# Eight conditioning blocks of the second layer worked off inside the prompt's sparse attention, and the attention's 32 heads run as one pipeline

## The chip, the cores and the metric

The kernel runs on one core of a Trainium2 chip. The metric is the device time of one execution in microseconds (us), the median of several runs. A core has five engines that run side by side and meet at semaphores: PE (matmul; its loads of stationary operands are listed apart as PEld), DVE (vector), ACT (scalar), POOL and SP. Each of them can issue DMA transfers, which move data between the device's memory and the core's on-chip memory. PE writes its results into eight banks of 2 KB per partition, `bank[0]` to `bank[7]`.

## The reference

One inference step of a two-layer decoder for a prompt of 512 tokens and 8 sample tokens with the same weights. Layer 1 has a retention mixer, layer 2 a sparse attention: an indexer scores the keys, and each query attends to its 128 best keys.

```python
def sparse_attend(q, qi, wi, q_pos, k_all, v_all, ki_all, topk):
    ...
    _, idx = lax.top_k(score, topk)
    ...
    logits = jnp.einsum('bqngd,bqknd->bqngk', qg, k_sel).astype(F32) * (DSA_HEAD_DIM ** -0.5)
    logits = jnp.where(valid[:, :, None, None, :], logits, -jnp.inf)
    p = jax.nn.softmax(logits, axis=-1).astype(v_sel.dtype)
    o = jnp.einsum('bqngk,bqknd->bqngd', p, v_sel)
...
def block(x, c, l, mixer, w_mod, b_mod, ln1_g, ln1_b, ln2_g, ln2_b,
          w_router, b_router, w_gate, w_up, w_down):
    mod = (jax.nn.silu(c) @ w_mod[l] + b_mod[l])[:, None, :]
    sh1, sc1, g1, sh2, sc2, g2 = jnp.split(mod, 6, axis=-1)
    y, st = mixer(x * (1 + sc1) + sh1)
    x = layer_norm(ALPHA * x + g1 * y, ln1_g[l], ln1_b[l])
    f = grouped_moe(x * (1 + sc2) + sh2, w_router, b_router, w_gate[l], w_up[l], w_down[l])
    x = layer_norm(ALPHA * x + g2 * f, ln2_g[l], ln2_b[l])
    return x, st
```

The conditioning vector `mod` of a layer has 6 x 1024 values for each of 9 rows (the prompt and the 8 sample tokens). The kernel makes it in 12 blocks of 512 columns, n = 0 to 11: blocks 0 to 3 are the shift and scale ahead of the mixer, 4 and 5 the gate g1, 6 to 9 the shift and scale ahead of the experts, 10 and 11 the gate g2. So the second layer's blocks 0 to 3 are wanted when its mixer begins, and blocks 4 to 11 not before its mixer has ended.

## The kernel before, in words

The 520 tokens are five tiles (`TILES`): four of the prompt (`NT`) with 128 rows, and one with the 8 sample tokens. The order of the instructions on each engine is written by hand, in one function for each engine, and every hand-over is a counting semaphore. The engines are in-order: an instruction that waits holds up all that stands behind it on its engine.

**A conditioning block.** Its weights are two halves of 1 MB (`("mod", 1, n, h)`). SP loads them through a ring of six 1 MB slots, `RING`, in the order of two lists, `seg0` (layer 1) and `seg1` (layer 2); a load waits until the slot's last user has released it. On PE a block is 16 matmuls that make partial sums (`mod_partial`, L760: 8 for each half, each half with its own wait), then, when ACT has copied them out (`take_part`, L1482), two matmuls that add them up and add the bias (L804, L805). ACT copies the result (L1681, L1684) and stores it into a small tensor `mod_d` (L1693). A trace lists each such matmul of 32-bit data as two, so that L804 and L805 read x2 there for one block, and 16 matmuls of L760 are 8 of the program.

**Where the second layer's blocks are now.** `NEXT = (0, 8, 12)`. Blocks 0 to 7 (`next_mods(0, ...)`) stand in layer 1's routing stage, between the retention mixer and the first layer's experts: steps 0 to 2 at its start, steps 3 and 4 between the tiles of the router, steps 5 to 8 behind the router, around the ranking matmuls L1156. Blocks 8 to 11 (`next_mods(1, ...)`) stand right behind layer 1's experts. Their 8 MB are the first of the `HEAD` = 10 loads that SP issues when the last expert's weights have been loaded; the other loads of `seg1` wait until the layer's experts are combined.

**The routing stage of a layer.** PE's router logits go to DVE, which works out the choice of experts in some 50 small steps (L2457 to L2591). In the middle it hands a table `mb` (L2518) to PE, which counts ranks (L1156), and DVE goes on with L2521. From the slots `dest_i` (L2557) POOL scatters the token rows (L2028), SP reads them back (L632), PE turns them (L693), DVE and ACT split them into two parts (L2611, L1741) and the first expert matmul (L1179) starts.

**After layer 1's experts.** POOL stores the last result (L2037) and gathers rows (L2054); ACT, when that store has landed, issues the four loads of scale and shift for the next layer (`scale_shift`, L1418, L1420); DVE folds them into the norm (L2150 to L2153) and then combines the tiles (L2677).

**The prompt's attention.** It runs over 4 query tiles of 8 heads, a head at a time, in a pipeline of steps that begins anew for each tile. In step s PE makes the logits of head s (L1287, t+1 blocks of 128 keys wide for tile t), turns the probabilities of head s - 3 (L693) and multiplies those of head s - 4 with the values (L1306, into `bank[6]` and `bank[7]` by turns). DVE adds the mask and takes the maximum (L2813), scales the last head's probabilities (L2802, L2804), and in the steps of the first three tiles does one round of choosing the keys for the last tile (L2734, L2736). ACT does the exponential (L1891) and copies (L1878, L1884). Ahead of it SP loads the samples' index keys and keys (L606, L610), behind it their values; ACT issues a 2 MB reload of the activations, `X` (L1867), at its start.

## Time and profile before

| | |
|---|---|
| Median of 3 runs | 1984.57 us (1984.02 to 1991.48) |
| Span of the profiled execution | 1988.7 us |
| Busy, share of that span: PE, DVE, ACT, POOL | 83%, 63%, 44%, 5% |
| Chain that ended last: PE, DVE, DMA, issue, ACT | 63%, 12%, 11%, 4%, 4% |
| Second layer's routing stage, from its first DVE step to the first expert matmul | 1595 to 1637 us |
| Layer 1's routing stage, the same | 703 to 752 us |
| Prompt's attention, from its first logits to its last | 1353 to 1431 us |

The profile gives the execution's span and no other time of its own; the span lies 4.1 us (0.2%) above the median. Its times are those of one execution, in us from the span's start. A row of the timeline has the start, the duration, the engine, the line of the kernel, the operation, what it writes and reads, the count, and in brackets how long the engine was idle before it and what ended that. ACTq and SPq are the queues' own instructions, the issue of DMAs. In the table of stretches a pair like "10.54 (x37)" is an engine's busy time and its instructions, PEclk is the clock that PE was granted (1.00 is 2.4 GHz, 0.50 is 1.2 GHz), and the DMA share is that of the core's 16 DMA engines.

### The profile page before, as it was taken

The page shows a single profiled execution, that of the slowest core. Times are in us where ns is not written, and L with a number is a line of the kernel's source. Part 1 is how long each engine was busy: PE and PEld are TensorE (multiplying, and loading weights), DVE is VectorE, ACT ScalarE, POOL GpSimd, SP SyncE. Part 2 cuts the span into 40 slices and gives each one's busy share as a digit, 9 for nine tenths or more (in the row PEclk, how much of TensorE's full clock was granted, in tenths as well). Part 3 has the DMA queues.
Part 4 walks back from the last instruction along what each step waited for, and adds up shares of the span by engine and source line. Part 5 has one row for each costly group of instructions (what it writes and reads, how often), then busy time and mean ns, then how long its engine had stood idle before and what let it go on. Part 6 is the DMA issues. An engine that isn't in the chain of part 4 may idle for free.

```text
span 1988.7 us, 22572 instructions
## 1 busy us (share of the span) xinstructions
PE 1660.3 (83%) x7575; PEld 1157.7 (58%) x7575; DVE 1247.2 (63%) x1843; ACT 881.6 (44%) x1052; POOL 99.7 (5%) x149
## 2 busy tenths in 40 slices
PE   4989999899899849999995679896888829999980
PEld 1655466664667517878870546554536618878760
DVE  3341754437445467898984623787425878988867
ACT  1232432333331326888862322323522228888751
POOL 0000100001000020000001000001000010000001
PEclk8999999999999868999996589996967759999995
DMA  9658942238133779999988122114002349999963
GB/s 323 255 213 302 324 149 86 73 128 295 64 140 129 255 260 351 390 391 392 394 319 314 67 83 67 43 38 155 1 22 97 128 163 389 391 392 393 391 238 127
DMA packets 199840, 434.11 MB, mean 218 GB/s; under 512 B 15905, under 2 KB 20017, under 8 KB 198726
## 3 DMA queue, kind: packets, MB, share of 16 engines
q1 hardware_dynamic: 174338, 339.04, 47.7%
q0 software_dynamic: 18384, 73.10, 9.6%
q10 hardware_dynamic: 7036, 20.93, 3.0%
q8 instruction: 45, 0.74, 0.1%
q14 instruction: 37, 0.30, 0.0%
HBM read 378.84 MB, written 66.78 MB: 224 GB/s over the span
## 4 chain that ended last, share of the span: by engine, by line
PE 63%; DVE 12%; DMA 11%; issue 4%; ACT 4%; DVEq 4%; POOL 1%; ACTq 0%; SPq 0%; POOLq 0%
PE bank L709 23%; PE bank L1179 19%; PE bank L693 5%; DMA RING<-in_w_gate 2%; DMA RING<-in_w_up 2%; ACT WH L1726 2%; PE bank L731 2%; PE bank L760 2%; DMA RING<-in_w_mod 1%; PE bank L1104 1%; DVE WL L2602 1%; DMA RING<-in_w_in_ret 1%; DMA RING<-in_w_in_dsa 1%; PE bank L700 1%; DVE RINGR L2104 1%
## 5 line engine op out<-in xcount | busy, mean ns | idle before, releaser
L2602 DVE TENSOR_TENSOR WL<-RING,WH 128x2048 fp32r<-128x2048 f32 x192 | 435.9, 2289 | 61.5 <-ACT WH L1726 61.0
L709 PE MATMUL bank<-RINGR,HTH 128*128 128x512 f32 (+3 forms) x1264 | 410.8, 409 | 9.1 <-DVE RINGR L2104 9.1
L1726 ACT ACTIVATE WH<-RING 128x2048 fp32r<-128x2048 f32 x192 | 364.9, 1916 | 118.6 <-PE bank L1179 104.0
L709 PEld LDWEIGHTS bank<-RINGR,HTH 128*128 128x128 f32 (+1 forms) x1264 | 231.8, 193 | 100.8 <-issue 35.2
L709 PE MATMUL bank<-RINGR,HTL 128*128 128x512 f32 (+3 forms) x632 | 252.6, 401 | 0.0
L2104 DVE TENSOR_TENSOR RINGR<-RING,RINGR 128x2048 fp32r<-128x2048 f32 (+1 forms) x48 | 106.1, 2211 | 194.1 <-PE bank L731 142.1
L693 PE MATMUL bank<-cst,M 128*128 128x128 f32 (+3 forms) x697 | 112.6, 292 | 137.5 <-DMA M<-h_d 54.4
L1179 PE MATMUL bank<-WH,HGH 128*128 128x512 f32 x512 | 204.5, 399 | 5.7 <-DVE HGL L2611 5.7
L1179 PE MATMUL bank<-WH,HGL 128*128 128x512 f32 x512 | 201.4, 393 | 0.0
L1179 PE MATMUL bank<-WL,HGH 128*128 128x512 f32 x512 | 201.3, 393 | 0.0
L693 PEld LDWEIGHTS bank<-cst,M 128*128 128x128 f32 (+3 forms) x697 | 88.1, 156 | 185.9 <-DMA M<-h_d 55.4
L1472 ACT ACTIVATE RINGR<-RING 128x2048 fp32r<-128x2048 f32 (+1 forms) x48 | 88.5, 1850 | 133.5 <-DMA RING<-in_w_out_ret 44.6
L709 PEld LDWEIGHTS bank<-RINGR,HTL 128*128 128x128 f32 (+1 forms) x632 | 121.4, 192 | 32.1
L1179 PE MATMUL bank<-WH,ATH 128*128 128x512 f32 x256 | 102.9, 402 | 15.6 <-DVE ATL L2627 15.6
L1179 PEld LDWEIGHTS bank<-WH,HGH 128*128 128x128 f32 x512 | 97.3, 190 | 27.2 <-issue 8.3
L1179 PEld LDWEIGHTS bank<-WH,HGL 128*128 128x128 f32 x512 | 97.2, 190 | 20.6
L1179 PEld LDWEIGHTS bank<-WL,HGH 128*128 128x128 f32 x512 | 97.4, 190 | 18.8
L1179 PE MATMUL bank<-WH,ATL 128*128 128x512 f32 x256 | 100.1, 391 | 0.0
L1179 PE MATMUL bank<-WL,ATH 128*128 128x512 f32 x256 | 99.9, 390 | 0.0
L760 PE MATMUL bank<-RING,CT 128*32 128x512 f32 x384 | 62.6, 740 | 28.8 <-DMA RING<-in_w_mod 24.0
L709 PE MATMUL bank<-RINGR,YTH 128*128 128x512 f32 x256 | 81.3, 399 | 1.2 <-ACT M L1644 1.2
L1179 PEld LDWEIGHTS bank<-WH,ATH 128*128 128x128 f32 x256 | 48.1, 188 | 28.0 <-DVE WL L2602 18.9
(334 smaller groups left out, 2244.0 us busy)
## 6 DMA issues: line engine op xcount, KB each, us to landing
RING<-in_w_gate SPq DMA_DIRECT2D x64, 1024.0 KB, 10.3
RING<-in_w_up SPq DMA_DIRECT2D x64, 1024.0 KB, 10.9
RING<-in_w_down SPq DMA_DIRECT2D x64, 1024.0 KB, 10.9
RING<-in_w_mod SPq DMA_DIRECT2D x48, 1024.0 KB, 10.3
RING<-in_w_in_ret SPq DMA_DIRECT2D x24, 1024.0 KB, 5.3
RING<-in_state_ret SPq DMA_DIRECT2D x16, 1024.0 KB, 7.4
out_ret_sample<-RING POOLq DMA_DIRECT2D x16, 1024.0 KB, 7.0
h_d<-y_d POOLq DMA_DIRECT2D x8, 1536.0 KB, 6.8
```

The lines of the kernel that those rows point to most:

```text
L693: last = pe.transpose(d_, s_, ident[0:r, 0:r])
L700: last = pe.matmul(out, lhs[:, k, :], w[:, k, :], start=start and k == 0, stop=stop and k == K - 1)
L709: last = pe.matmul(out, x_[:, c, :], w_[:, c, :], start=start and c == n == 0, stop=stop and c == 3 and n == 2)
L731: last = pe.matmul(bk[32 * c:32 * c + DEC, :], x_[:, 4 * key[-1] + c, :], w[:, c, :], start=first, stop=final)
L760: last = pe.matmul(out[32 * c:32 * c + 32, :], CT[:, 4 * h + c, :], w[:, c, :], start=h == 0, stop=h == 1)
L1104: last = pe.matmul(bank[6 + j][:, :], KN[:, c, (2 * hh + j) * P:(2 * hh + j + 1) * P], vv, start=True, stop=True)
L1179: done = pe.matmul(out, x_[:, c, :], w_[:, u % SPLIT, c, :], start=start and c == n == 0, stop=stop and c == 3 and n == 2)
L1472: act.activation(hi(key, 4, w), slot(key, 4, w), ACT.Copy).then_inc(S("w_hi"), 1)
L1726: act.activation(WH[:, u % SPLIT, :, :], raw(u % RAW), ACT.Copy).then_inc(S("hi_rdy"), 1)
L2104: TT(lo(key, 4, w), slot(key, 4, w), hi(key, 4, w).bitcast(F32), ALU.subtract).then_inc(S("w_lo"), 1)
L2602: TT(WL[:, u % SPLIT, :, :], raw(u % RAW), WH[:, u % SPLIT, :, :].bitcast(F32), ALU.subtract)\
```

## The change

`NEXT` becomes (0, 4, 12). Blocks 0 to 3 stay in layer 1's routing stage (steps 0 to 4, where step 4 is now only the sum of block 3); what stood behind the router there and behind the experts is gone. Blocks 4 to 11 go into the prompt's attention, one for each four steps (`MOD_STEP`): the partial sums in the first, ACT's copy in the second, the sum in the third, ACT's result in the fourth and the store in the one after. Their 16 loads stand in `seg1` behind the samples' index keys and keys and ahead of the values, in three of the ring's slots by turns. `HEAD` becomes 3: two loads of 160 KB and one of 1 MB, all of the next mixer's weights. The attention's 32 heads become one run of steps, without a new beginning at each query tile, and since the blocks take `bank[7]`, all heads put their result into `bank[6]`. The bias of the second layer is loaded when the first layer's tiles have been combined, and the second layer's gate waits for all of its blocks.

```diff
-        NEXT, NEXT_AT = (0, 8, 12), EARLY + len(LATE)
+        NEXT, NEXT_AT = (0, 4, 12), EARLY + len(LATE)
+        MOD_STEP = 4
...
+        others = seg1.at
+        for i, (n, h) in enumerate((n, h) for n in range(NEXT[1], NEXT[2]) for h in range(2)):
+            seg1.at = others + i % 3
+            seg1.add(("mod", 1, n, h), [("mod_pp", 2 * (NEXT_AT + n) + h + 1)])
+        seg1.at = others
         for h in range(2):
             seg1.add(("vpg", h), [("s_pv", KVH)])
...
-        HEAD = 2 * (NEXT[2] - NEXT[1]) + 2
+        HEAD = 3
...
+        HEADS = NT * QH
+        PV = bank[6][:, 0:P]
...
+            def last_mods(s):
+
+                i, part = divmod(s, MOD_STEP)
+                n = NEXT[1] + i
+                if n < NEXT[2] and part == 0:
+                    if i:
+
+                        pe.wait_ge(S("mod_ev"), NEXT_AT + n)
+                    mod_partial(1, n, bank[7])
+                elif n < NEXT[2] and part == 2:
+                    if i == 0:
+                        pe.wait_ge(S("const_in"), 16 * (N_CONST + 2))
+                    biased_sum(n, LAST_MP[:, n % 2, :], NEXT_B[1], bank[7])
...
                 if m == 1:
-                    next_mods(0, 0, 1, 2)
+                    next_mods(0, 1, 2)
...
-                if l == 0:
-                    next_mods(0, 5, 6, 7)
                 pe.wait_ge(S("out_ev"), TILES * (m + 1))
...
-                if l == 0:
-                    next_mods(0, 8)
                 pe.wait_ge(S("tables"), l + 1)
...
-            next_mods(1, *range(NEXT[1], NEXT[2] + 1))
-            pe.wait_ge(S("mod_ev"), NEXT_AT + NEXT[2])
             modulated(2)
...
+            def pv(a):
+                t, h = divmod(a, QH)
+                pe.wait_ge(S("pt_ev"), a + 1)
+                if a:
+                    pe.wait_ge(S("ot_ev"), a)
...
+            for s in range(HEADS + LAG + 1):
+                if s < HEADS:
+                    logits(s)
+                if LAG <= s < HEADS + LAG:
+                    turn_p(s - LAG)
+                if s > LAG:
+                    pv(s - LAG - 1)
+                last_mods(s)
...
+            def last_mods(s):
+
+                i, part = divmod(s, MOD_STEP)
+                n = NEXT[1] + i
+                if n < NEXT[2] and part == 1:
+                    take_part(NEXT_AT + n, LAST_MP[:, n % 2, :], bank[7])
+                elif n < NEXT[2] and part == 3:
+
+                    act.wait_ge(S("next_st"), 16 * n)
+                    take_vectors(n, LAST_ST[:, :], bank[7])
+                elif part == 0 and NEXT[1] < n <= NEXT[2]:
+                    next_store(n - 1, LAST_ST[:, :])
...
             act.dma_start(X[0:DEC, NT, :], x_d[SEQ:TOK, :]).then_inc(S("x_in"), 16)
+            act.wait_ge(S("cmb"), TILES)
+            next_bias(1)
...
             act.wait_ge(S("x_rdy"), 2 * TILES)
+            act.wait_ge(S("next_st"), 16 * NEXT[2])
             gate_norm(2)
```

The names in the rows that follow: `RING` and `CT` are a block's weights and the conditioning inputs, `cst` holds constants, `BC` the second layer's bias, `M` and `rotc` are working memory. In PE's order, from the router's fourth tile to the ranking matmuls of layer 1, before:

```order
L700 MATMUL bank<-wr,HT 128x16 x8
L760 MATMUL bank<-RING,CT 32x512 x8
L804 MATMUL bank<-M,cst 9x512
L805 MATMUL bank<-M,cst 9x512
L693 MATMUL bank<-cst,M 128x8 x8
...
L700 MATMUL bank<-wr,HT 8x16 x8
L760 MATMUL bank<-RING,CT 32x512 x8
L804 MATMUL bank<-M,cst 9x512
L805 MATMUL bank<-M,cst 9x512
L760 MATMUL bank<-RING,CT 32x512 x8
```

And the same place now (line numbers are 8 higher, the sums are L798 and L799):

```order
L708 MATMUL bank<-wr,HT 128x16 x8
L798 MATMUL bank<-M,cst 9x512
L799 MATMUL bank<-M,cst 9x512
L701 MATMUL bank<-cst,M 128x8 x8
...
L708 MATMUL bank<-wr,HT 8x16 x8
```

The partial sums of block 4 between the router's tiles and everything of the blocks behind the router are gone; the sum of block 3 has stayed.

PE's order at the start of the prompt's attention, before (L1287 logits, L693 the turning of probabilities, L1306 probabilities by values):

```order
L693 MATMUL bank<-cst,M 128x8 x2
L1287 MATMUL bank<-M 128x128 x4
L693 MATMUL bank<-cst,M 128x128
L1287 MATMUL bank<-M 128x128
L693 MATMUL bank<-cst,M 128x128
L1306 MATMUL bank<-M 128x128
L1287 MATMUL bank<-M 128x128
```

And now (L1303 logits, L701 turning, L1322 by values, L768 a block's partial sums, L798 and L799 its sum):

```order
L701 MATMUL bank<-cst,M 128x8 x2
L1303 MATMUL bank<-M 128x128
L768 MATMUL bank<-RING,CT 32x512 x8
L1303 MATMUL bank<-M 128x128 x2
L798 MATMUL bank<-LAST_MP,cst 9x512
L799 MATMUL bank<-BC,cst 9x512
L1303 MATMUL bank<-M 128x128
L701 MATMUL bank<-cst,M 128x128
L1303 MATMUL bank<-M 128x128
L701 MATMUL bank<-cst,M 128x128
L1322 MATMUL bank<-M 128x128
L768 MATMUL bank<-RING,CT 32x512 x8
```

Four logits stood in a row; now a block's 16 partial sums stand behind the first of them, its sum behind the third, and the next block's partial sums two heads later.

On SP's queue, between the last load of the samples' keys and the first of their values, now (before, the rows of the cache's keys and values stood there without the middle one):

```order
L618 DMA RING<-in_cache_k 128x256
L598 DMA RING<-in_w_mod 128x4x512 x16
L611 TENSOR_LOAD ptab
L611 ISA x2
L618 ISA
L618 DMA RING<-in_cache_v 128x256
```

All 16 loads of 1 MB have come in between, each with its wait for its slot.

## Rows read from the trace of the kernel before

**Rows 1.** Timeline of DVE, layer 1's routing stage.

```profile
717.03 0.17 DVE L2521 COPY M<-bank 128x16 f32<-128x16 f32 x1 [4.54 <-PE bank L1156]
...
722.63 0.17 DVE L2557 CAST dest_i<-M 128x5 int32<-128x5 f32 x1
```

**Rows 2.** Timeline of DVE, the second layer's routing stage.

```profile
1605.39 0.17 DVE L2521 COPY M<-bank 128x16 f32<-128x16 f32 x1 [0.86 <-PE bank L1156]
...
1610.99 0.17 DVE L2557 CAST dest_i<-M 128x5 int32<-128x5 f32 x1
```

**Rows 3.** Timeline of PE, layer 1's routing stage.

```profile
693.64 3.64 PE L760 MATMUL bank<-RING,CT 128*32 128x512 f32 x16
...
708.30 1.92 PE L760 MATMUL bank<-RING,CT 128*32 128x512 f32 x16 [0.68 <-ACT M L1684]
710.04 1.02 PE L804 MATMUL bank<-M,cst 128*9 128x512 f32 x2
...
751.63 0.79 PE L1179 MATMUL bank<-WH,HGH 128*128 128x512 f32 x1 [1.50 <-DVE HGL L2611]
```

**Rows 4.** Timeline of PE, the second layer's first expert matmul.

```profile
1636.67 0.79 PE L1179 MATMUL bank<-WH,HGH 128*128 128x512 f32 x1 [4.20 <-DVE HGL L2611]
```

**Rows 5.** Chain that ended last, behind layer 1's experts: start, duration, what.

```profile
1047.69 8.87 DMA y_d<-Y
...
1057.72 11.97 DMA SC<-mod_d
```

**Rows 6.** Timeline of DVE and PE, behind layer 1's experts.

```profile
1069.77 1.23 DVE L2150 TENSOR_TENSOR M<-rotc,BC 128x1024 f32<-128x1024 f32 x1 [22.73 <-DMA SC<-mod_d]
...
1097.47 1.94 PE L693 MATMUL bank<-cst,M 128*128 128x128 f32 x8 [9.28 <-DVE M L2095]
```

**Rows 7.** Timeline of POOL and ACT, behind the second layer's experts.

```profile
1932.54 0.53 POOL L2037 DMA_DIRECT2D y_d<-Y  x1 [4.82 <-DVE Y L2634]
1935.92 0.18 POOL L2048 TENSOR_TENSOR dest_c<-zero_i 1x1 int32<-1x1 int32 x1 [2.84 <-DMA y_d<-Y]
...
1942.99 1.15 ACT L1804 ACTIVATE M<-M,gates 128x1024 f32<-128x1024 f32 x1 [11.20 <-DMA M<-y_d,dest_i]
```

**Rows 8.** Stretches behind the experts of layer 1 and of layer 2.

```profile
1050.00:1060.00 10.00, 1.93 (x8) 0.20 (x8) 0.00 (x0) 0.60 (x1) 2.16 (x3) 0.67 1.04 389
...
1931.00:1945.00 14.00, 0.16 (x1) 0.00 (x0) 1.44 (x2) 1.75 (x2) 4.57 (x6) 0.61 0.53 176
```

**Rows 9.** The prompt's attention by query tile: stretch, PE, PEld, DVE, ACT, POOL, PEclk, DMA share, GB/s.

```profile
1353.00:1374.00 21.00, 10.54 (x37) 7.38 (x35) 17.26 (x63) 7.63 (x31) 0.29 (x1) 0.52 0.75 248
1374.00:1392.00 18.00, 14.47 (x63) 10.82 (x62) 10.54 (x46) 8.89 (x33) 0.00 (x0) 0.71 0.04 14
1392.00:1409.00 17.00, 14.95 (x90) 10.51 (x88) 9.56 (x40) 10.79 (x33) 0.00 (x0) 1.00 0.00 1
1409.00:1431.00 22.00, 19.87 (x123) 14.21 (x121) 11.13 (x40) 12.90 (x35) 0.00 (x0) 1.00 0.00 1
```

**Rows 10.** Timelines of ACT and SP, the start of the prompt's attention.

```profile
1352.34 0.39 ACTq L1867 DMA_DIRECT2D X<-x_d  x1
...
1353.49 16.69 SPq L610 DMA_DIRECT2D RING<-in_cache_v  x16
```

**Rows 11.** A stretch while the reload of `X` runs.

```profile
1358.00:1360.00 2.00, 0.61 (x3) 0.18 (x1) 1.74 (x6) 0.17 (x2) 0.00 (x0) 0.50 1.02 402
```

**Rows 12.** Timeline of DVE, the first query tile.

```profile
1354.17 0.29 DVE L2813 CUSTOM_DVE_ANT_0 M<-bank,cst 128x128 f32<-128x128 f32 x1
...
1370.32 0.29 DVE L2813 CUSTOM_DVE_ANT_0 rotc<-bank,cst 128x128 f32<-128x128 f32 x1 [0.18 <-issue]
...
1375.91 0.42 DVE L2813 CUSTOM_DVE_ANT_0 M<-bank,M 128x256 f32<-128x256 f32 x1 [1.15 <-PE bank L1287]
```

**Rows 13.** Timeline of PE, a block's partial sums and sum behind layer 1's experts.

```profile
1061.50 1.93 PE L760 MATMUL bank<-RING,CT 128*32 128x512 f32 x8 [4.26 <-DMA RING<-in_w_mod]
1063.21 1.91 PE L804 MATMUL bank<-M,cst 128*9 128x512 f32 x2
```

More of the change, by code:

```diff
@@ L785, in late_partial, with biased_sum, next_mods @@
                     pending = True
-            def next_mods(g, *steps):
+            def biased_sum(n, part, row, out):
+                pe.wait_ge(S("mod_pv"), NEXT_AT + n + 1)
+                pe.matmul(out[0:DEC + 1, :], C("sel"), part, start=True, stop=False)
+                pe.matmul(out[0:DEC + 1, :], ident[0:12, n:n + 1].to_broadcast([12, DEC + 1]), row, start=False, stop=True)\
+                    .then_inc(S("mod_mm"), 1)
+            def next_mods(*steps):
+                banks = (bank[3], bank[5])
@@ new lines, in logits, with turn_p @@
+                if a >= 2:
+                    pe.wait_ge(S("lg_ev"), a - 1)
+                pe.matmul(bank[2 + a % 2][:, 0:L], DQT[:, h, cols(t)], DKT[:, h // GRP, 0:L],
+                          start=True, stop=True).then_inc(S("lg_ps"), 1)
+            def turn_p(a):
+                t = a // QH
+                pe.wait_ge(S("p_rdy"), a + 1)
+                if a >= 2:
+                    pe.wait_ge(S("pt_ev"), a - 1)
+                transposes([bank[4 + a % 2][:, q * P:(q + 1) * P] for q in range(t + 1)],
+                           [E[a % 4][:, q * P:(q + 1) * P] for q in range(t + 1)], "pt_ps")
@@ L1690, in next_store, with take_vectors @@
[L1690 to L1695 removed]
+            def take_vectors(n, dst, src):
+                act.wait_ge(S("mod_mm"), NEXT_AT + n + 1)
+                if n in (2, 3, 8, 9):
+                    act.activation(dst, src[0:DEC + 1, :], ACT.Identity, bias=C("ones", DEC + 1)[:, 0:1],
+                                   scale=1.0).then_inc(S("mod_ev"), 1)
+                else:
+                    act.activation(dst, src[0:DEC + 1, :], ACT.Copy).then_inc(S("mod_ev"), 1)
```

220 lines of the change are left out of this document (88 added, 132 removed).

## The prediction

> **What bounds the kernel now.** I read the page's chain of waits first, then the timelines at the two places where the second layer's blocks stand now, then the attention that is to take eight of them. PE holds 63% of the chain, but none of the three places is plain PE work.
>
> In layer 1's routing stage DVE waits 4.54 us for the ranking matmuls [rows 1]; the same wait in the second layer, where no blocks stand, is 0.86 us [rows 2]. PE was working off blocks: 1.92 us of partial sums and two pairs of 1.02 for each [rows 3]. Behind layer 1's experts the chain is made of two DMAs: 8.87 us for the store of the last result and 11.97 us for scale and shift [rows 5], and DVE sits idle for 22.73 us [rows 6]. The 16 DMA engines are full there (1.04, 389 GB/s), with the blocks' 8 MB; behind the second layer's experts, where none are loaded, they are at 0.53 [rows 8], and the store lands within 3.4 us of its start [rows 7].
>
> In the attention the four query tiles take 21, 18, 17 and 22 us, and PE is busy for 10.54, 14.47, 14.95 and 19.87 of them [rows 9]. DMA has room there, PE less and less of it. The first tile is paced by DVE (17.26 us busy: a round of choosing keys in each step).
>
> The profiled span is 1988.7 us, 4.1 above the median; the change's difference is worked out in the span's times and then set against the median of 1984.57.
>
> **Part A, the routing stage.** The wait for the ranking matmuls falls from 4.54 to the other layer's 0.86: -3.7 [rows 1, 2]. From `dest_i` to the first expert matmul layer 1 takes 751.63 - 722.63 = 29.0 us [rows 1, 3], the second layer 1636.67 - 1610.99 = 25.7 [rows 2, 4]. The difference is the weight loads that come late, when the ring's slots have been freed by the blocks, and then run beside the scatter of rows; without blocks 4 to 7 they are loaded well before. I take -4.3: the second layer's -3.3 is one end; there PE still waited 4.20 us for DVE [rows 4], and 1.5 without that wait (as in layer 1 [rows 3]) would be the other end, -6.0. At step 4 a partial sum of 3.64 us goes [rows 3]; PE's clock may turn low there without it, so I take -1.5 between 0 and -3.6. The copies of ACT and its four stores there go too; they stood behind nothing that waits. Sum -9.5, from -7 to -13.
>
> **Part B, behind the experts.** SP now issues 1.3 MB there in place of 9.3. The store needs 3.4 us in the second layer [rows 7] and 8.87 here [rows 5]; beside 1.3 MB, which at 389 GB/s pass in 3.4 us, I take 5.0: -3.9. Scale and shift take 11.97 us [rows 5]. In the second layer the gather of a tile, the nearest transfer, is copied 7.1 us after its store landed (1942.99 - 1935.92 [rows 7]); with a full 7.1 us the gain is -4.9, with half of that -8.4. I take 6.0: -6.0. Sum -9.9, from -6 to -13. PE's own time for these four blocks is worth nothing: it waited 9.28 us for DVE after them [rows 6]. The next mixer's weights come no later, since its first three loads are still ahead of the combining.
>
> **Part C, the attention.** Here three things are added and one is removed.
>
> First the start. PE's first block stands behind the first logits, and its weights stand on SP's queue behind the keys, whose issue ends where the values' begins, 1353.49 [rows 10]. Three loads are issued at once, and ACT has issued the 2 MB of `X` a microsecond earlier [rows 10]. Of `X` alone the DMA engines are full, 1.02 at 402 GB/s [rows 11]. Two halves and `X` are 4 MB, at 402 GB/s 10.4 us, so the second half lands near 1364, and its last 8 matmuls take 1.93 at the low clock that the pause leaves [rows 13]. The second head's step on DVE, at 1354.17 before [rows 12], comes at about 1366.5: +12. DVE can't use the pause, since its choosing of keys stands behind that head. If half the engines' time goes to the block alone, the halves land after 5.4 us: +7. If the third load passes too before them, 5 MB: +15. I take +12.
>
> By the Trainium skill (DMA: Bandwidth & Descriptors, Issuing engines are not separate DMA queues) transfers started by different engines run on the same 16 DMA engines and interleave, which speaks against putting these loads beside the reload; without it, the loads having the rate for themselves, the pause would be near 7 and the sum 5 us lower. The trace agrees as far as it goes: the share did not pass 1.04 with several engines issuing [rows 8].
>
> Then the first tile's remaining steps: DVE's 2.7 us for each, (1370.32 - 1354.17) / 6 [rows 12], cover a block's 1.92 + 2 x 1.0 at the high clock in four steps, but not in the steps it falls into at 1.2 GHz (3.86 for the partial sums and 3.8 for the sum [rows 13]); PE's 10.54 us of the tile plus two blocks at 7.5 are 25.5 against 21. I take +2 (0 to +5). The pause between the first and second tile, 1375.91 - 1370.32 - 2.7 = 2.9, goes: -1.5, since the next tile's heads are longer.
>
> Second tile: two blocks at 2.4 GHz are 2 x 3.8 = 7.6 (from 708.30 to 712.1 [rows 3]); its idle time is 18 - 14.47 = 3.5 and a good part of its work was at the low clock (0.71) [rows 9]. If the denser work lifts the clock to 1.00, 14.47 shrinks to about 10.3 (x 0.71, if it was spread evenly); with 7.6 that is 17.9, as long as the tile was, and at most the old 3.5 of waits come on top. If the whole tile runs at 1.2 GHz, two blocks are 15.2, and with 3.5 of idle time filled and the rest of its work at most 1.3 longer it is +13. I take +1.
>
> Third and fourth tile: the clock is 1.00, so nothing is to be had from it. Four blocks are 15.2 us, and PE's idle time was 2.05 + 2.13 [rows 9]: +11.0 if all of it is filled, which also uses up what the merged steps save at the tile's border, +15.2 if none. I take +11.5.
>
> One result bank in place of two costs nothing as long as ACT's copy is done within a step; the shortest step here, a tile's time over 8 heads, is 17 / 8 = 2.1 us [rows 9], and a copy of eight times that width is 1.15 [rows 7]. The last block's store and the wait ahead of the second layer's gate are covered by the out-projection. The values' loads come later, behind all 16 blocks' halves, but nobody reads them before the attention's end.
>
> Sum 12 + 2 - 1.5 + 1 + 11.5 = +25, from +12 to +38.
>
> **The sum.** -9.5 - 9.9 + 25 = +5.6: 1984.57 + 5.6 = 1990.2.
>
> **The rivals.**
> Slower: the attention stays at 1.2 GHz through its second tile, because each block leaves PE waiting in between and DVE's steps stay thin. Against the forecast the second tile gives +13 in place of +1, the first +5 in place of +2: 1990.2 + 15 = 2005. For it speaks that the clock was 0.52 and 0.71 in the first two tiles [rows 9]; against it that these blocks are PE's densest work there. It decides from a granted clock below about 0.8 in the second tile.
>
> Faster: the first loads land with a pause of 6 only, the first tile's other steps hide their blocks, the second tile comes out at -2 with its idle time filled at 2.4 GHz, and the last two at the lower end. Then C is 6 + 0 - 1.5 - 2 + 11 = +13.5, and with A and B at their better ends, -13 each, the sum is -12.5: 1972. For it speaks that PE idles 18 of the 78 us [rows 9]; against, that more than half of that lies in the first tile, where the loads hold PE.
>
> The change doesn't do what it says: the blocks leave the old places, but the time there is held by something else, the scatter of rows in A and the gather of rows in B, which both stay. Then A is -3.7, B -4 and the whole -3.7 - 4 + 25 = +17: 2002. The second layer's shorter stage speaks against it [rows 2, 4].
>
> **How the numbers follow.** Forecast (1980 to 2000) 0.61, slow clock 0.14, gain held elsewhere 0.12, faster 0.13. The range leaves out the outer half of each of the three others: 1975 to 2004. A measurement of this kernel can tell about 0.5% from no change, 9.9 us. Below 1974.6 lies most of the faster case, 0.12; above 1994.5 the two slow cases and the forecast's upper edge, 0.32; between them 0.56.
>
> **What would show it.** A is right if DVE's wait at L2521 is under 1.2 us and `dest_i` to the first expert matmul 23 to 26 us. B is right if DVE's idle time ahead of L2150 falls from 22.7 to 12 to 14 us. C is right if PE has one wait of about 12 us for a block's weights behind the first logits, and if the attention as a whole, first logits to last result, grows from 78 to about 103 us. Wrong would be the sum if that wait is under 5 us, if the last two tiles grow by less than 8 us, or if the clock in the second tile stays near 0.7.

## The result: slower by 1.1%, and the profile after

The changed kernel takes 2007.77 us (median; 2007.58 to 2016.28) against 1985.28 for the kernel before in the same rounds, a ratio of 1.0115 with an interval of [1.0091, 1.0139]. In a second set of shared rounds it was 2012.0 against 1989.09, 1.0109 [1.0084, 1.0135]. That is about 22 us slower where 5.6 were forecast, and it lies above the range (1975 to 2004). The direction of the middle value was right. Both gains came, the second of them smaller than forecast, and the price in the attention was larger than the sum had it.

The profiled execution has a span of 2005.9 us. It is read against the groups of before in the same order. In the rows of after, line numbers are higher (L1303 logits, L768 a block's partial sums, L798 and L799 its sum, L1322 probabilities by values, L2841 DVE's mask and maximum, L1911 ACT's copy of a head's result).

**Layer 1's routing stage.** DVE's wait for the ranks and `dest_i`, and PE's first expert matmul, to be set beside [rows 1] and [rows 3]:

```profile
707.89 0.17 DVE L2550 COPY M<-bank 128x16 f32<-128x16 f32 x1 [0.87 <-PE bank L1178]
...
713.49 0.17 DVE L2586 CAST dest_i<-M 128x5 int32<-128x5 f32 x1
...
738.01 0.79 PE L1199 MATMUL bank<-WH,HGH 128*128 128x512 f32 x1 [1.50 <-DVE HGL L2640]
```

The wait is 0.87 us, the one of the second layer [rows 2], and `dest_i` to the first expert matmul takes 24.5 us in place of 29.0.

**Behind layer 1's experts.** The chain that ended last (start, duration, what) and DVE's wait, to be set beside [rows 5] and [rows 6], and the loads that ACT issues at the same time:

```profile
1033.96 7.41 DMA y_d<-Y
...
1042.49 5.63 DMA SC<-mod_d
```

```profile
1032.62 0.35 ACTq L1449 DMA_DIRECT2D BC<-mod_d  x1
1033.01 0.51 ACTq L1451 DMA_DIRECT2D BC<-in_ln_g  x1
1033.55 0.50 ACTq L1451 DMA_DIRECT2D BC<-in_ln_b  x1
...
1048.20 1.23 DVE L2179 TENSOR_TENSOR M<-rotc,BC 128x1024 f32<-128x1024 f32 x1 [14.90 <-DMA SC<-mod_d]
```

DVE's idle time fell from 22.73 to 14.90 us; 12 to 14 were asked for.

**The attention.** Stretches of it: the first pause, the rest of the first query tile, the second, third and fourth tile by their first and next tile's logits, and the drain (columns as in [rows 9]):

```profile
1333.30:1347.30 14.00, 4.60 (x18) 0.91 (x19) 1.42 (x6) 1.78 (x3) 0.76 (x2) 0.50 1.02 374
1347.30:1365.20 17.90, 15.19 (x56) 5.88 (x53) 12.52 (x48) 5.55 (x22) 0.00 (x0) 0.63 0.69 240
1365.20:1387.50 22.30, 18.61 (x95) 8.71 (x94) 13.15 (x53) 9.42 (x36) 0.00 (x0) 0.92 0.57 196
1387.50:1410.60 23.10, 21.22 (x120) 11.08 (x118) 9.62 (x42) 11.07 (x36) 0.00 (x0) 1.00 0.54 187
1410.60:1436.00 25.40, 24.74 (x136) 12.91 (x135) 10.63 (x39) 13.16 (x36) 0.00 (x0) 1.00 0.24 74
1436.00:1444.10 8.10, 6.74 (x54) 5.83 (x53) 1.75 (x7) 4.43 (x11) 0.00 (x0) 1.00 0.42 118
```

From the first logits to the first matmul behind the attention it is 110.8 us, where it was 78.2. The timeline of PE at its start shows the pause:

```profile
1333.34 0.80 PE L1303 MATMUL bank<-M 128*128 128x128 f32 x2 [0.27 <-ACT M L1857]
1337.91 1.94 PE L768 MATMUL bank<-RING,CT 128*32 128x512 f32 x8 [3.78 <-DMA RING<-in_w_mod]
1345.44 1.93 PE L768 MATMUL bank<-RING,CT 128*32 128x512 f32 x8 [5.59 <-DMA RING<-in_w_mod]
1347.30 1.22 PE L1303 MATMUL bank<-M 128*128 128x128 f32 x4
```

What PE waited for, and what DVE waited for, in the attention of the changed kernel (total us, times, longest):

```profile
PE bank L768 <- DMA RING<-in_w_mod: 9.4, 2, 5.6
PE bank L1322 <- ACT HT L1911: 8.3, 13, 1.5
```

```profile
DVE M L2841 <- PE bank L1303: 30.4, 10, 13.1
DVE rotc L2841 <- PE bank L1303: 17.5, 11, 3.0
```

Of DVE's waits 13.1 us are the pause at the start; before, the same two rows were 12.8 and 3.6. PE is busy for 91.1 us and idle for 19.7; before it was busy for 60.1 and idle for 18.1 of the same stage. So PE's busy time grew by 31 us and the stage by 32.6. (The blocks' own rows are 38.4 us, at 3.8 for a block at the high clock and up to 7.6 at the low one; the heads' rows got shorter, since the mean granted clock was 0.86 in place of 0.80.) The idle time is as long as it was, but not the same: 9.4 us of it are the two waits for loads, so the rest fell from 18.1 to 10.3.

By query tile, from a tile's first logits to the next tile's, and for the fourth to the first matmul behind the attention, in us. Where the heads run as one pipeline, the last four heads of a tile end in the next tile's stretch.

| kernel | tile 1 | tile 2 | tiles 3 and 4 | PE busy in 3 and 4 |
|---|---|---|---|---|
| before | 22.2 | 18.0 | 37.9 | 33.8 |
| before_again | 22.3 | 17.8 | 37.9 | 33.8 |
| after | 31.9 | 22.3 | 56.6 | 52.7 |
| after_again | 35.1 | 23.8 | 56.6 | 52.7 |
| merge_one | 17.3 | 19.2 | 39.5 | 36.1 |
| merge_two | 17.0 | 18.1 | 36.6 | 35.7 |
| two_banks | 32.7 | 23.5 | 53.4 | 51.8 |
| narrow_blocks | 28.3 | 20.3 | 46.3 | 42.4 |

The kernels other than before and after are told of in the experiments. In tiles 3 and 4 the granted clock is 1.00 in all eight, and two profiles of one kernel agree there within 0.1 us.

**Where the time went, in all profiles.** Three stages, in us, read from each kernel's timelines: "routing" from layer 1's first conditioning matmul behind its mixer to the first expert matmul; "behind experts" from DVE's last copy of an expert's result to the combining of the first tile; "attention" from the first logits to the first matmul behind it.

| kernel | routing | behind experts | attention | ratio to before, in shared rounds |
|---|---|---|---|---|
| before | 93.5 | 30.9 | 78.2 | |
| before_again | 90.8 | 30.8 | 78.0 | |
| after | 81.8 | 23.0 | 110.8 | 1.0115 [1.0091, 1.0139] |
| after_again | 81.9 | 27.1 | 115.5 | 1.0109 [1.0084, 1.0135] |
| merge_one | 90.9 | 30.9 | 76.0 | 0.9982 [0.9968, 0.9996] |
| merge_two | 87.7 | 31.3 | 71.7 | 0.9967 [0.9951, 0.9983] |
| rank_between | 88.5 | 31.3 | 71.8 | 0.9958 [0.9943, 0.9973] |
| two_banks | 81.5 | 23.6 | 109.6 | 1.0088 [1.0066, 1.0109] |
| x_late | 81.2 | 23.7 | 107.5 | (one time) |
| three_later | 81.4 | 27.1 | 106.9 | (one time) |
| three_fixes | 81.5 | 23.5 | 97.8 | 1.0015 [0.9998, 1.0032] |
| loads_first | 83.1 | 24.5 | 131.5 | 1.0205 [1.0181, 1.0229] |
| spread | 96.7 | 26.4 | 71.7 | 1.0030 [1.0016, 1.0045] |

The other stretches of the program (up to the routing, the experts, from the combining to the attention, from there to the end) differ by up to 2 to 6 us each among these profiles, with no sign that goes with the change; only spread stands out, as told below.

### The profile page after: what moved, and what is told of

Its sections match the earlier page's. It is cut to its first block, busy times and chain, and to the rows that moved or that the text cites. A ratio compares the mean times of both kernels' runs of the same rounds, so it can differ in the third digit from the quotient of the medians.

```text
span 2005.9 us, 22580 instructions
## 1 busy us (share of the span) xinstructions
PE 1654.8 (83%) x7575; PEld 1156.2 (58%) x7575; DVE 1247.4 (62%) x1843; ACT 876.9 (44%) x1052; POOL 101.0 (5%) x149
## 4 chain that ended last, share of the span: by engine, by line
PE 61%; DVE 12%; DMA 11%; issue 5%; ACT 5%; DVEq 3%; SPq 2%; POOL 1%; ACTq 0%; POOLq 0%
PE bank L717 22%; PE bank L1199 18%; PE bank L701 4%; DMA RING<-in_w_gate 3%; DMA RING<-in_w_mod 2%; ACT WH L1757 2%; PE bank L768 2%; DMA RING<-in_w_up 2%; PE bank L739 2%; DVE WL L2631 1%; PE bank L1128 1%; DVE RINGR L2133 1%; PE bank L708 1%; PE bank L1124 1%; DMA RING<-in_w_in_dsa 1%
## 5 line engine op out<-in xcount | busy, mean ns | idle before, releaser
L701 PE MATMUL bank<-cst,M 128*128 128x128 f32 (+3 forms) x697 | 110.7, 288 | 168.3 <-DVE M L2124 54.9
L701 PEld LDWEIGHTS bank<-cst,M 128*128 128x128 f32 (+3 forms) x697 | 88.1, 155 | 215.1 <-DVE M L2124 64.4
L1489 ACT ACTIVATE RINGR<-RING 128x2048 fp32r<-128x2048 f32 (+1 forms) x48 | 88.5, 1850 | 133.6 <-DMA RING<-in_w_out_ret 44.6
L768 PE MATMUL bank<-RING,CT 128*32 128x512 f32 x384 | 59.1, 705 | 18.8 <-DMA RING<-in_w_mod 16.1
L1199 PEld LDWEIGHTS bank<-WH,ATH 128*128 128x128 f32 x256 | 48.1, 188 | 28.5 <-DVE WL L2631 19.4
```

The costliest lines, as they stand in the source:

```text
L701: last = pe.transpose(d_, s_, ident[0:r, 0:r])
L768: last = pe.matmul(out[32 * c:32 * c + 32, :], CT[:, 4 * h + c, :], w[:, c, :], start=h == 0, stop=h == 1)
L1199: done = pe.matmul(out, x_[:, c, :], w_[:, u % SPLIT, c, :], start=start and c == n == 0, stop=stop and c == 3 and n == 2)
L1489: act.activation(hi(key, 4, w), slot(key, 4, w), ACT.Copy).then_inc(S("w_hi"), 1)
```

## The experiments

### before_again and after_again: what one profile is worth

Both kernels once more, unchanged.

> The kernel before, once more, for a second profile: the first one has a span of 1988.7 us while the median run is near 1985. If its own stretches vary by some us where the granted clock falls differently, this one differs by 2 to 5 us in one or two places and the changed kernel's small losses outside the attention (2.4 us in the index stage, 1.9 ahead of the second routing stage, 1.9 in the second experts) are the clock's. If it agrees within 1 us everywhere, those losses belong to the change.

> The changed kernel once more, beside the kernel before in the same rounds. The stages of the profiles add up to +15 us (routing -10, behind the experts -7.5, attention +32.6), the first medians stand 22.5 apart. Theory: the stages are the whole of it and the kernel before varies by some us from run to run, so in shared rounds the difference is 14 to 19 us (0.7 to 1.0%), and a second profile has the attention within 2 us of 110.8. Rival: the change costs 5 us more somewhere that the first profile didn't show: 20 to 24 us again.

The second profile of before has a span of 1993.1 us, 4.4 longer than the first, and the places differ: its routing stage is 2.7 shorter, the stage between the attention and the second experts 2.1 longer. So the small losses that the changed kernel seemed to have outside its three stages (1.9 to 2.4 us each) need not be the change's. The second profile of after has a span of 2013.4 us. Its attention is 115.5 us, since the pause for the first loads was longer, and the stage behind the experts 27.1. These are the two rows of PE's waits and of the chain that differ:

```profile
PE bank L768 <- DMA RING<-in_w_mod: 12.8, 2, 11.0
```

```profile
1036.42 8.17 DMA y_d<-Y
1045.71 8.94 DMA SC<-mod_d
```

With the stages of the second pair of profiles (-8.9, -3.7, +37.5) the sum is +24.9, with the first pair (-11.7, -7.9, +32.6) it is +13.0; the timed difference of 22 to 23 lies between them. The expectation of 14 to 19 us was wrong, and the time came out as its rival said, 20 to 24. But the rival's reason, a loss in some other place, was not found: outside the three stages the first pair differs by +4.2 us and the second by -4.6. The mean of the two sums is 19.0, so some 3 us of the timed difference stay open. In the changed kernel two of the stages, those that wait for DMA, differ by 4 to 5 us between its two profiles.

### merge_one and merge_two: the merged heads alone

All blocks stay at their old places; only the attention's loops are merged, with one result bank (merge_one) or with two. The marked lines set merge_two against merge_one:

```diff
             for s in range(HEADS + LAG + 1):
                 if s < HEADS:
                     logits(s)
...
-        PV = bank[6][:, 0:P]
+        PV = [bank[6][:, 0:P], bank[7][:, 0:P]]
...
-                if a:
-                    pe.wait_ge(S("ot_ev"), a)
+                if a >= 2:
+                    pe.wait_ge(S("ot_ev"), a - 1)
```

> The kernel before, with only the merged run of 32 heads and one result bank; all blocks at their old places. Theory: the borders between tiles save 3 to 8 us of the attention's 78, the one bank gives part of it back: 1977 to 1985 us, attention 70 to 78 us. Rival: merging itself is what costs (the steps of one tile held by the longer ones of the next, the single bank): slower than before, attention over 80 us.

> The kernel before with the merged run of 32 heads and two result banks, every block at its old place. Theory: attention 71 to 73 us in place of 78.1 (71.7 in the kernel with the blocks spread), so 0.2 to 0.4% faster than before, 4 to 7 us. Rival: one bank or two makes no difference, as with the blocks between: attention 75 to 77, 1 to 3 us faster.

Merged, the attention takes 76.0 us with one bank and 71.7 with two (71.7 and 71.8 in spread and rank_between, which have two as well). PE's waits in merge_one and in merge_two:

```profile
PE bank L1306 <- ACT HT L1881: 11.9, 16, 1.7
```

```profile
PE bank L1306 <- ACT M L1875: 10.7, 10, 2.3
```

So merging is worth 6.5 us, and the one bank gives 4.3 of them back, 3.0 of that in tiles 3 and 4; it is not free. With two banks PE is idle for 0.84 of the 36.57 us of tiles 3 and 4, where it was idle for 4.2 of 37.9 before:

```profile
1380.81:1394.57 13.76, 13.57 (x79) 9.65 (x78) 9.65 (x42) 9.48 (x33) 0.00 (x0) 1.00 0.00 1
1394.57:1417.38 22.81, 22.16 (x147) 17.17 (x145) 12.30 (x44) 15.12 (x42) 0.00 (x0) 1.00 0.00 1
```

The merged run takes up this idle time by itself. The wait for the copy of a head's result goes with the second bank, and a shorter one for the copy of the probabilities takes its place. The merged heads are no part of the loss. Both theories hold (merge_one's time, 1985.52 us, is half a us over its upper end). merge_two beats both kernels: 1980.34 us against 1988.69 for the kernel before in shared rounds.

### two_banks: the second bank with the blocks in between

```diff
-        PV = bank[6][:, 0:P]
+        PV = [bank[6][:, 0:P], bank[1][:, 0:P]]
```

> The changed kernel with the heads' results in two banks by turns (a free one beside the one). Theory: PE's waits for ACT's copy of a result, 8.3 us in the profile of the changed kernel, are a part of the loss: 3 to 8 us faster than the changed kernel (2000 to 2005), the attention 103 to 108 us in place of 110.8. Rival: the wait only moves to the copy of the probabilities or to DVE: within 1 us of the changed kernel.

The attention is 109.6 us, 1.1 shorter, and its pause for the first loads was 1.4 longer. PE's wait for the result's copy (8.3) is gone; this stands in its place:

```profile
PE bank L1322 <- ACT M L1905: 5.5, 8, 1.5
```

By the attention as a whole this is the rival's outcome: with the blocks in between, most of the wait moves to the next copy of the same engine. By the total (1.0088 beside 1.0115, with overlapping intervals) one can't tell it from nothing. But the whole mixes in the longer pause and a lower clock in tile 2 (0.85 where it was 0.92). Tiles 3 and 4, which repeat within 0.1 us, are 53.4 us in place of 56.6. There the second bank is worth 3.2 us, about as much as without blocks (3.0):

```profile
1384.96:1407.13 22.17, 21.32 (x120) 11.06 (x118) 9.62 (x42) 11.09 (x36) 0.00 (x0) 1.00 0.58 198
1407.13:1438.33 31.20, 30.52 (x187) 18.64 (x186) 12.37 (x45) 17.61 (x47) 0.00 (x0) 1.00 0.30 85
```

### loads_first, x_late and three_later: the pause at the start

Three ways to shorten it. The first loads ahead of the samples' pages on SP's queue:

```diff
+        ahead = seg1.keys[-16:-13]
+        del seg1.keys[-16:-13]
+        i0 = seg1.keys.index(("ipg",))
+        seg1.keys[i0:i0] = ahead
```

> The changed kernel with the first three of the blocks' loads ahead of the samples' index keys and keys on SP's queue, so that they have landed when the attention begins. Theory: the pause of 13 us behind the first logits goes, 9 to 13 us faster (1995 to 1999), attention 98 to 102 us. Rival: the pause only moves: DVE's choosing of keys and the low clock hold the first tile, or the samples' keys come late and hold the stage behind the attention: less than 5 us faster.

This kernel is 2.0% slower than the one before, and slower than the changed one; the attention takes 131.5 us. SP's queue, and PE's row at the second block:

```profile
1312.71 15.39 SPq L602 DMA_DIRECT2D RING<-in_w_mod  x3
1329.09 25.75 SPq L618 DMA_DIRECT2D RING<-in_cache_kidx  x32
1355.60 16.68 SPq L622 DMA_DIRECT2D RING<-in_cache_k  x16
1372.32 61.14 SPq L602 DMA_DIRECT2D RING<-in_w_mod  x13
```

```profile
1377.73 1.94 PE L772 MATMUL bank<-RING,CT 128*32 128x512 f32 x8 [26.36 <-DMA RING<-in_w_mod]
```

The first block's weights were there, and its pause was gone; in its place PE waited 6.6 us for the bias. (ACT issues the bias behind the reload at the attention's start, in the changed kernel at 1334.35, and not already when the first layer's tiles have been combined.) And the loads' slots came free only by 1328, so the 48 page loads, 42 us of issuing, moved behind that and into the attention, and the fourth load stood behind them. The rival was right in kind (the pause moves) and both were wrong in size.

The reload of the activations at the 17th step, out of the first loads' way:

```diff
-            act.dma_start(X[:, 0:NT, :], x_d[0:SEQ, :].rearrange("(t p) d -> p t d", p=P)).then_inc(S("x_in"), 16)
...
                 last_mods(s)
+                if s == 16:
+                    act.dma_start(X[:, 0:NT, :], x_d[0:SEQ, :].rearrange("(t p) d -> p t d", p=P)).then_inc(S("x_in"), 16)
```

> The changed kernel with the 2 MB reload of the activations issued at the attention's 17th step in place of its start. Theory: the pause behind the first logits is the two loads' own time plus the reload that shares the DMA engines with them: 4 to 6 us of it go, attention 104 to 107 us. Rival: the reload is not in the way, the third load and the keys' pages ahead on the queue are: attention within 1.5 us of 110.8.

The attention is 107.5 us, 3.3 less, and PE's wait for the loads 6.1 in place of 9.4. That points the theory's way, at a size under its lower end, but it is one profile, and the two profiles of the changed kernel differ in this wait by 3.4 us (9.4 and 12.8). What the reload costs is not shown.

The blocks three heads later:

```diff
-                i, part = divmod(s, MOD_STEP)
+                i, part = divmod(s - 3, MOD_STEP)
```

> The changed kernel with every block's steps three heads later (the last ends with the last step). Theory: the first heads go on while the first loads land, so that about 3 steps of 2.6 us lie in the pause and the wait for the first loads is 3 to 6 us in place of 9.4 to 10.8: attention 103 to 106 us. Rival: DVE and the low clock hold these steps anyway, and the last block, now in the drain, costs it back: over 109.

The attention is 106.9 us, 3.9 less. PE waits 8.1 us for the loads, and less than 3 x 2.6 was won; this too is within what two profiles of one kernel differ by.

### thin_blocks and narrow_blocks: what PE's work on a block costs

```diff
-                    for c in range(4):
+                    for c in range(1 if l == 1 and n >= NEXT[1] else 4):
```

> The changed kernel with a quarter of each attention block's partial-sum matmuls (4 of 16 in the trace's count; the other three column groups of the second layer's blocks 4 to 11 are left out), all loads, waits, copies and stores kept. Theory: in the attention every us of PE work of a block lies on the path, since PE's idle time there is spent waiting for other engines and isn't filled: 12 matmuls less at 0.12 us each are 1.44 us a block, 8 blocks 11.5 us (a little more in the cold first tile): attention near 99 us in place of 110.8. Rival: the time is made by waits (the loads, the copies), PE's work being hidden: attention over 106.

Leaving out three of the four column groups saved nothing that can be seen: the attention took 115.1 us (110.8 and 115.5 in the changed kernel), with a wait for the first loads of 11.1 in it. A block of thin_blocks, and one of the changed kernel:

```profile
1405.31 1.90 PE L768 MATMUL bank<-RING,CT 128*32 128x512 f32 x4
```

```profile
1401.06 1.92 PE L768 MATMUL bank<-RING,CT 128*32 128x512 f32 x16
```

Four matmuls, as the trace counts them, took as long as sixteen. The experiment did not take away what it was to take away, so it says nothing on the theory. Its successor makes only 128 of a block's 512 columns and so shortens each matmul (the two matmuls of the sum are cut in the same way):

```diff
-                        last = pe.matmul(out[32 * c:32 * c + 32, :], CT[:, 4 * h + c, :], w[:, c, :], start=h == 0, stop=h == 1)
+                        last = pe.matmul(out[32 * c:32 * c + 32, 0:wide], CT[:, 4 * h + c, :], w[:, c, 0:wide], start=h == 0, stop=h == 1)
```

> The changed kernel with the attention's eight blocks made for 128 of their 512 columns (partial sums and sum; the other columns of the second layer's blocks 4 to 11 are left out), all loads, waits, copies and stores kept. Leaving out column groups of 32 did not shorten a block (4 matmuls of L768 took 1.90 us where 16 took 1.92), so this shortens each matmul instead: 3.8 us of a block become about 1. Theory: PE's work on the blocks is unhidden, so 8 x 2.8 to 2.9 us go: attention 86 to 92 us in place of 110.8, with the pause for the first loads still in it. Rival: waits make the time, PE's work fills idle time: over 100.

(The totals of both say nothing: with these values the second layer's experts get other tokens.) The attention is 95.0 us, 15.8 less, between the two expectations. One row holds the whole attention, in narrow_blocks and in the changed kernel:

```profile
1331.82:1426.81 94.99, 72.30 (x465) 48.97 (x465) 48.97 (x191) 45.55 (x144) 0.73 (x2) 0.78 0.63 219
```

```profile
1333.34:1444.10 110.76, 91.09 (x465) 45.31 (x466) 49.04 (x191) 45.41 (x144) 0.72 (x2) 0.86 0.55 190
```

PE's busy time fell by 18.8 us and the stage by 15.8, 0.84 of it. (The blocks' own rows fell by more, from 38.4 to 14.1 us, and the heads' rows grew, with a granted clock of 0.78 where it was 0.86.) The mean hides two cases. Tiles 3 and 4, in narrow_blocks and in the changed kernel:

```profile
1380.48:1398.43 17.95, 16.07 (x120) 10.99 (x118) 9.60 (x42) 11.07 (x36) 0.00 (x0) 1.00 0.71 251
1398.43:1426.81 28.38, 26.36 (x188) 18.65 (x186) 12.36 (x45) 17.58 (x47) 0.00 (x0) 1.00 0.32 97
```

```profile
1387.53:1410.60 23.07, 21.19 (x120) 11.05 (x118) 9.62 (x42) 11.07 (x36) 0.00 (x0) 1.00 0.54 187
1410.60:1444.10 33.50, 31.48 (x188) 18.74 (x187) 12.38 (x45) 17.59 (x47) 0.00 (x0) 1.00 0.28 85
```

Here PE's busy time fell by 10.2 us and the stretch by 10.2: every microsecond of a block lies on the path. In tiles 1 and 2 PE's busy time fell by 8.6 and the stretch by 5.5, but there two profiles of the changed kernel differ by 4.8.

### three_fixes: all remedies of the start and the bank together

The edits of two_banks, x_late and three_later in one kernel.

> The changed kernel with two result banks, the reload of the activations at the 17th step and the blocks three steps later, together. Theory: the pause at the start is used up by the three steps and the copy wait is gone; what is left over the merged attention with two banks (71.7 us in the run that has it) is PE's work on the blocks, 8 x 3.9 = 31 us: attention 101 to 104 us, 1995 to 2000 us, still slower than before. Rival: the three overlap and together give no more than the best of them: attention 106 to 107.

The attention is 97.8 us, 3 under the theory's lower end. That is 13.0 us less than in the changed kernel, where the three remedies one by one took off 1.1, 3.3 and 3.9. So together they give more than the best of them, as the theory had it, and the times bear this out (1.0015 beside 1.0115). By single profiles one can't tell whether they simply add up. The whole attention in three_fixes and in merge_two:

```profile
1329.62:1427.43 97.81, 88.97 (x465) 45.36 (x465) 49.01 (x191) 45.15 (x144) 0.72 (x2) 0.90 0.59 205
```

```profile
1345.65:1417.38 71.73, 58.40 (x304) 43.09 (x304) 49.08 (x191) 38.13 (x128) 0.73 (x2) 0.79 0.24 77
```

With 3.1 us of waits for loads left at the start, the eight blocks cost 26.1 us over the same attention without them, for 30.6 more of PE's busy time. PE's idle time fell from 13.3 to 8.8 us, so some 4.5 us of it were filled, all in tiles 1 and 2; in tiles 3 and 4 it is 0.84 in both. The whole kernel is level with before (1.0015, interval 0.9998 to 1.0032) and 10 us over merge_two. That is the idea's balance with all remedies that were tried: 26 us in the attention for 12.6 to 19.6 elsewhere.

### spread and rank_between: the old places, used better

spread is merge_two with blocks 4 to 7 behind the ranking matmuls and the loads of 8 to 11 held back until scale and shift have landed:

```diff
                 if l == 0:
-                    next_mods(0, 8)
+                    next_mods(0, 4, total=False)
+                    next_mods(0, 5, 6, 7, 8)
...
+                    sp.wait_ge(S("bc_in"), 2 * 64)
                     for key in seg1.keys[:HEAD]:
                         load(key)
```

rank_between, also from merge_two, only moves the ranking matmuls ahead of the last two of the block steps:

```diff
-                    next_mods(0, 5, 6, 7)
+                    next_mods(0, 5, 6)
...
-                    next_mods(0, 8)
+                    next_mods(0, 7, 8)
```

> The kernel before with its blocks at the two old stages, but not ahead of what is waited for there: blocks 4 to 7 behind the ranking matmuls, where PE then waits 26 us for the scattered rows, and the 8 MB of blocks 8 to 11 loaded only when scale and shift have landed; the heads merged, with two banks. Theory: A's shorter wait (-9 us from the router to dest_i) and B's (-8) come without the attention's +32: 1966 to 1975 us, under the kernel before by 12 to 20. Rival: the blocks' later loads hold the experts' first weights or the next mixer's, and the gains are given back there: within 5 us of the kernel before.

> As merge_two, and the ranking matmuls stand ahead of the last two of layer 1's block steps in place of one. Theory: DVE's wait for them falls from 4.5 to about 1 us and dest_i comes 3.5 us earlier, while the last block's slots come free within a us of before, so the experts' first loads are not later: another 2 to 4 us, 8 to 11 us under the kernel before (0.4 to 0.6%). Rival: the experts' first loads are what the stage waits for, and dest_i's gain is given back: within 1.5 us of merge_two.

spread got `dest_i` early and lost it again: the experts' first loads go into the slots that the blocks leave, and were issued from 722.97 on (from 706.36 in merge_two). Between `dest_i` and the first expert matmul stand 39.7 us. Behind the experts PE waited for the held-back loads:

```profile
722.97 1.23 SPq L621 DMA_DIRECT2D RING<-in_w_gate  x2
```

```profile
1075.38 1.94 PE L763 MATMUL bank<-RING,CT 128*32 128x512 f32 x8 [26.16 <-DMA RING<-in_w_mod]
```

From the combining to the attention it is 285 us in place of 275, and the kernel, with an attention of 71.7, is slower than before: the theory was wrong, the rival right in kind. rank_between shows the same in small: DVE's wait is 1.13 us, `dest_i` comes 2.2 earlier after the router than in merge_two, and from there to the first expert matmul it is 30.6 in place of 28.5. The experts' first loads start 2.7 us later than in merge_two. The rival was right; the kernel can't be told from merge_two. So in this stage an earlier `dest_i` was worth something only where the slots came free earlier too. The change did both: its first loads for the experts were issued from 659.87 on, some 50 us before `dest_i`.

## Why the prediction was right or wrong, point by point

**Part A, right.** Forecast -9.5 between -7 and -13; the profiles give -8.9 and -11.7. Each piece came as its row said: the wait fell to the second layer's 0.86, and 24.5 us from `dest_i` on is inside the 23 to 26 asked for. That the loads come earlier, and not only the ranks, was part of the reasoning; rank_between and spread, where the ranks alone came earlier and nothing was won, show that it was needed.

**Part B, right in sign, too large.** Forecast -9.9 between -6 and -13; the profiles give -7.9 and -3.7. The store took 7.4 and 8.2 us where 5.0 were taken, scale and shift 5.6 and 8.9 where 6.0 were. What failed is the choice of the store's neighbours. The sum set it beside SP's 1.3 MB, but SP had issued these by 1027.1, 7 us ahead of it. What ran beside it are ACT's three broadcasts of 512 KB each (L1449, L1451), issued from 1032.62 on, 1.3 us ahead of it. From 1032 to 1042 us ACT's queue moved 1.61 MB, POOL's 0.79 and SP's 0.03. At the second layer's end, the proxy, ACT's queue moved 0.03 MB from 1931 to 1945 us, beside the store and the gathers [rows 7, 8]. The stretch with the store:

```profile
1032.00:1040.00 8.00, 0.58 (x3) 0.15 (x1) 0.69 (x1) 0.60 (x1) 0.53 (x1) 0.76 0.88 281
```

The DMA engines are at 0.88 where the proxy had 0.53 [rows 8]. No run takes the broadcasts away, so their price is not measured by itself.

**Part C, the start, right in the first profile.** Forecast a pause of 12 us between 7 and 15. The second head's logits came at 1347.3 in place of about 1334, 13 us later, with two waits of 3.8 and 5.6 for the halves where one was forecast. In the second profile they came 17 us after the first, over the upper end. The bound of 7 is worked out wrongly: 2 MB at 402 GB/s are 5.2 us with all of the engines' time, and the text has 5.4 with half of it. From 1332.5 to 1347.5 us SP's queue, with the loads, moved 3.12 MB and ACT's, with the reload, 2.15 MB, at a DMA share of 1.02 in the pause. The block's loads did not have the rate to themselves. The Trainium skill's rule (DMA: Bandwidth & Descriptors, Issuing engines are not separate DMA queues), that transfers started by different engines run on the same 16 DMA engines and interleave, agrees with this.

**Part C, the first tile, right.** +12.5 were forecast to the first logits of the second tile; 9.6 (31.9 in place of 22.2) and 12.9 were measured.

**Part C, the second tile, too low.** Forecast +1; measured +4.3 and +6.0. The clock rose as hoped, from 0.73 to 0.92 and 0.86, but it did not pay for the two blocks: PE's busy time grew by 4.1 and 5.5 us, and its idle time, 3.5 and 3.4 before, was 3.7 and 3.9 after.

**Part C, the third and fourth tile: the step that failed.** Forecast +11.5; measured +18.6 in both pairs of profiles, over the prediction's upper bound of +15.2. The step gave PE's idle time in these tiles, 2.05 + 2.13 us, to the blocks, and it charged nothing for the single result bank. Tiles 2, 3 and 4 of the kernel before, with PE idle for 7.7 us of them (columns as in [rows 9]):

```profile
1374.81:1392.84 18.03, 14.51 (x65) 10.93 (x65) 9.78 (x44) 8.96 (x32) 0.00 (x0) 0.73 0.00 1
1392.84:1409.94 17.10, 15.05 (x90) 10.65 (x89) 9.56 (x40) 10.67 (x32) 0.00 (x0) 1.00 0.00 1
1409.94:1430.78 20.84, 18.73 (x114) 13.28 (x113) 11.13 (x40) 12.38 (x32) 0.00 (x0) 1.00 0.00 1
```

The runs show it in three steps. Merging the heads with two banks takes tiles 3 and 4 from 37.9 to 36.6 us and PE's idle time from 4.2 to 0.8, so the idle time was used up before a block came. The four blocks on top, with two banks, make 53.4: 16.8 us more, and 16.1 more of PE's busy time. The single bank makes 56.6: 3.2 more. narrow_blocks bears out the price of the blocks: PE's busy time and the stretch fall by the same 10.2 us. The sum had noticed that the merged steps and the blocks share the idle time, but took it as filled all the same. With PE busy for 89% of these tiles before, there was little to fill. With the second tile's and the start's this makes the attention's +32.6 (9.6 + 4.3 + 18.6, rounded) where +25 were forecast.

**Why idle time was filled in one place and not in another** is shown in part. In the first tile, where PE was idle for 10.5 of 22.2 us before, all idle time but the waits for loads fell to 2.7. A head goes from PE's logits to DVE's maximum, ACT's exponential, PE's turning, ACT's copy and PE's product, so some of PE's idle time may be the time of the other engines on the same head, which a block only pushes along. No run separates that from PE simply being full.

**The one bank, wrong.** It was costed at nothing because ACT's copy fits into a step. It does, but on ACT the copy stands behind the same step's exponential and the copy of the probabilities: PE waited 8.3 us for it, 3.8 of them in tiles 3 and 4, and the bank's price there is 3.0 us without the blocks and 3.2 with them.

**The merged heads**, costed at a pause at the first border and nothing more, are worth 6.5 us with two banks.

**The sum.** The attention's +32.6 and +37.5 lie inside the range that the prediction gave for part C alone, 12 to 38, and part B's second value lies outside its own. The narrower range of the whole did not leave room for both at once. None of the three signs of being wrong came (a first wait under 5 us, tiles 3 and 4 growing by less than 8, a clock near 0.7 in tile 2): they watched for too little growth in the last tiles, and too much came.

**The rivals.** The slow clock did not hold the second tile. The rival that gains are held elsewhere did not come. None of the rivals named what came, that the merged heads leave PE no idle time to give to the blocks and that the one bank has a price.

## What to carry to other kernels

An engine's idle time in a stage is not room for other work until it is known what else in the same change will use it. Here merging the loops used it up, and where PE was busy for nine tenths of the time, each microsecond of added work cost a whole one. Without such knowledge take the unhidden bound. A buffer that is taken away is costed by what stands ahead of its copy on the copying engine, not by the copy's own length. A move out of two waiting places into a busy one has to win by the sum of all three, and the part of it that needs no price (merging the loops, with two result buffers) may be the whole of the gain. When a proxy stage is used for DMA times, list every transfer of every queue that is under way in the same microseconds there and here.

## What the runs showed of the hardware

Four matmuls with 32 columns of stationary data each, on the four 32-column groups of the array, took together what one took: 16 entries of L768 in 1.92 us, and 4 entries, with three groups left out, in 1.90. Taking groups away saved nothing; a shorter moving side did: with 128 columns in place of 512 all rows of L768 in the attention took 7.1 us in place of 20.3.

One profile carries more chance than expected: between two profiles of the changed kernel the stages that wait for DMA moved by 4 to 5 us (the attention 110.8 and 115.5, the stage behind the experts 23.0 and 27.1), while its last two query tiles, at a granted clock of 1.00 and with no load to wait for, agreed within 0.1.
